# Two-layer decoder trunk with PEER: head 5 scored for all four tiles in a row, and the attention pairs of a stage in eight consecutive slots

### What does this kernel compute?

```python
for i in range(DEPTH):                                   # DEPTH = 2
    if i % 2 == 0:
        h = h + stick_breaking_attention(rmsnorm(h, sb_norm[j]), sb_w_qkv[j], sb_w_o[j])
    else:
        h = h + sliding_window_attention(rmsnorm(h, sw_norm[j]), sw_w_qkv[j], ...)
    h = h + peer(rmsnorm(h, ffn_norm[i]), peer_w_query[i], peer_sub_keys[i], peer_u[i], peer_v[i])

def peer(...):
    q = (xt @ w_query).reshape(T, PEER_HEADS, 2, PEER_HALF)
    sc = jnp.einsum('thpc,hpnc->thpn', q, sub_keys)
    top_s, top_i = lax.top_k(sc, PEER_TOPK)              # 16 of 128 keys for each half
    ...                                                  # 16 of the 16 x 16 pairs: expert, gate
    h = jnp.einsum('cd,chkd->chk', xc, expert_u[ec])     # rows of peer_u, 4 KB each
    coef = gc * jax.nn.gelu(h)
    return jnp.einsum('chk,chkd->cd', coef, expert_v[ec])  # rows of peer_v
```

### What does the change do?

Head 5 joins heads 6 and 7 in running half 0 and half 1 one behind the other, so its weights stay for both. The pairs of a stage stand in eight slots in a row: 1 to 8, 22 to 29 and 34 to 41. Layer 1's turns, slots 30 and 42, are now slots in which a job is scored, and it is the job that needs this norm; its scoring is put behind the norm in that slot. Stages 2 and 3 project keys for pair 4 in a slot that follows another pair, so this is put behind the add of that pair.

```diff
-NORM_SLOTS = {2: 19, 3: 33}
-PAIR_SLOTS = {1: [1, 2, 4, 5, 7, 8, 9, 10], 2: [20, 21, 22, 23, 25, 26, 27, 28], 3: [34, 35, 36, 37, 39, 40, 41, 42]}
-TURN_SLOTS = {1: 11, 2: 29, 3: 43}
-
-
-ORDER = [(hd, 0) for hd in range(6)] + [(6, 0), (6, 1), (7, 0), (7, 1)] + [(hd, 1) for hd in range(6)]
+NORM_SLOTS = {2: 21, 3: 33}
+PAIR_SLOTS = {1: list(range(1, 9)), 2: list(range(22, 30)), 3: list(range(34, 42))}
+TURN_SLOTS = {1: 9, 2: 30, 3: 42}
+
+
+ORDER = ([(hd, 0) for hd in range(5)] + [(hd, half) for hd in range(5, 8) for half in range(2)]
+         + [(hd, 1) for hd in range(5)])
@@ TensorE, slot(n)
                 if before is None:
-                    if i is None and job is not None:
+                    if i is None and job is not None and turned is None:
                         start_score(job)
...
                 if i is None:
-                    if job is not None:
+                    if job is not None and turned is None:
                         if before is not None:
                             start_score(job)
                         v_rows(2, 4)
...
-                    v_rows(6, TOPK)
+                    if job is not None and turned is not None:
+                        v_rows(6, 8)
+                        pe.wait_ge(xT_ready, 2 * NT * (2 * turned + 2))
+                        start_score(job)
+                        v_rows(8, 10)
+                        peer_query(job, 1)
+                        v_rows(10, 12)
+                        peer_scores(job)
+                        v_rows(12, 13)
+                        pe.wait_ge(scores_ready, job + 1)
+                        v_rows(13, TOPK)
+                    else:
+                        v_rows(6, TOPK)
...
                     if i % GROUP == 0:
+                        if before is not None:
+                            project_k1(p, i)
                         project_v1(p, i)
```

### Where does the old version spend its time?

One profiled execution on the slowest core, in us unless ns is written; L12 is line 12 of the kernel. 1 busy time (PEld: TensorE's weight loads), 2 busy tenths in 40 slices (PEclk: granted clock), 3 DMA queues, 4 the chain that ended last, 5 costly groups with the idle time before them and its releaser, 6 DMA issues.

```text
span 3088.8 us, 31035 instructions
## 1 busy us (share of the span) xinstructions
PE 2448.1 (79%) x9168; PEld 1046.9 (34%) x9168; DVE 2326.1 (75%) x5659; ACT 632.9 (20%) x2156; POOL 1968.6 (64%) x2114
## 2 busy tenths in 40 slices
PE   8958888987777787888877877887777777777777
PEld 6645343543222243333322333433322212222211
DVE  2387878778777778888877778878877777777774
ACT  2323131332110222222310222132211011110111
POOL 1146766667777666576567656666677766667775
PEclk9979998999999998899999989999999999999999
DMA  9989999999999999999999999999999999999998
GB/s 292 288 322 404 409 385 410 383 385 400 408 409 406 405 384 363 388 402 402 386 409 410 405 332 380 401 398 371 360 409 409 410 411 410 410 410 408 407 396 345
DMA packets 377556, 1198.35 MB, mean 388 GB/s; under 512 B 36912, under 2 KB 96816, under 8 KB 374832
## 3 DMA queue, kind: packets, MB, share of 16 engines
q0 software_dynamic: 294912, 1073.87, 88.4%
q1 hardware_dynamic: 82480, 122.51, 11.7%
HBM read 1179.46 MB, written 28.57 MB: 391 GB/s over the span
## 4 chain that ended last, share of the span: by engine, by line
PE 27%; DMA 27%; DVE 24%; POOL 10%; issue 9%; ACT 1%; SPq 0%; DVEq 0%; ACTq 0%; POOLq 0%
DMA u_ring<-in_peer_u,expert 19%; PE acc L1107 11%; DVE u_ring L1486 9%; DMA v_ring<-in_peer_v,row_expert 8%; POOL v_ring L561 5%; PE qk_bank L897 5%; POOL u_ring L561 5%; PE vo_bank L904 2%; DVE h L1494 1%; DVE h L1339 1%; PE vo_bank L1038 1%; DVE x_cur L1482 1%; PE z_bank L950 1%; PE t_bank L1027 1%; DVE top L1400 1%
## 5 line engine op out<-in xcount | busy, mean ns | idle before, releaser
L1107 PE MATMUL acc<-v_ring,weight 128*32 128x512 f32 x4096 | 1533.4, 635 | 373.4 <-DMA v_ring<-in_peer_v,row_expert 316.1
L1486 DVE CUSTOM_DVE_ANT_0 u_ring<-u_ring,x_cur 128x1024 f32<-128x1024 f32 x1024 | 1224.7, 1216 | 398.2 <-DMA u_ring<-in_peer_u,expert 383.2
L561 POOL DMA_INDIRECT v_ring<-in_peer_v,row_expert x1024 | 975.3, 952 | 612.4 <-PE acc L1107 345.1
L561 POOL DMA_INDIRECT u_ring<-in_peer_u,expert x1024 | 975.7, 953 | 359.0 <-issue 296.6
L1107 PEld LDWEIGHTS acc<-v_ring,weight 128*32 128x32 f32 x4096 | 332.0, 113 | 1360.4 <-DMA v_ring<-in_peer_v,row_expert 705.2
L897 PE MATMUL qk_bank<-xT,peer_w 128*128 128x256 f32 x992 | 228.5, 384 | 0.0
L754 ACT ACTIVATE weight<-row_mask,row_coef 128x32 f32<-128x32 f32 x1024 | 224.0, 307 | 2.2
L737 ACT ACTIVATE gelu_exp<-g 128x16 f32<-128x16 f32 x64 | 13.6, 213 | 941.6 <-DVE g L1503 941.6
L897 PEld LDWEIGHTS qk_bank<-xT,peer_w 128*128 128x128 f32 x992 | 185.1, 191 | 48.3 <-issue 25.2
L1494 DVE TENSOR_TENSOR h<-acc,h 128x512 f32<-128x512 f32 x128 | 81.9, 681 | 38.3 <-PE acc L1107 38.3
L557 POOL TENSOR_SCALAR_AFFINE_SELECT work<-work 128x128 f32<-128x128 f32 x32 | 13.8, 445 | 135.5 <-ACT work L649 135.1
(11 more groups left out here) (210 smaller groups left out, 2455.7 us busy)
## 6 DMA issues: line engine op xcount, KB each, us to landing
peer_w<-peer_laid SPq DMA_DIRECT2D x20, 1152.0 KB
u_ring<-in_peer_u,expert POOLq DMA_INDIRECT x1024, 13.4
v_ring<-in_peer_v,row_expert POOLq DMA_INDIRECT x1024, 13.3
peer_laid<-in_peer_w_query SPq DMA_DIRECT2D x10, 1024.0 KB, 7.3
wo<-in_sb_w_o SPq DMA_DIRECT2D x16, 512.0 KB
peer_w<-in_peer_w_query SPq DMA_DIRECT2D x8, 1024.0 KB
w_queries<-in_sw_w_qkv SPq DMA_DIRECT2D x4, 2048.0 KB, 33.1
wo<-in_sw_w_o SPq DMA_DIRECT2D x32, 256.0 KB, 7.4
```

What stands on the lines that cost most here:

```text
L561: pool.indirect_dma_start(ring[:, slot, :], None, table.rearrange("l e d -> (l e) d"), bass.IndirectOffsetOnAxis(ap=rows, axis=0), element ...
L1107: ins = pe.matmul(acc[c][g * GROUP_ROWS:(g + 1) * GROUP_ROWS, :], weight[:, octet_of(k), :], v_ring[:, k % SLOTS, c * BANK:(c + 1) * BANK] ...
L1486: dve.tensor_tensor_reduce(row, row, x_cur[:], 1.0, 0.0, ALU.mult, ALU.add, hid[:, n % 2, k:k + 1]).then_inc(u_slots_free, 1)
```

### How fast was the old version?

| | |
|---|---|
| median of 3 runs | 3099.13 us (3095.45 to 3099.38) |
| the profiled execution, its time and its span | 3090.89 us, 3088.8 us |
| PE, DVE, ACT, POOL busy | 79%, 75%, 20%, 64% of the span |
| moved by DMA | 1198.35 MB, mean 388 GB/s |
| of it by the gathers' queue | 1073.87 MB |
| granted TensorE clock, mean | 0.947 of full speed |
| chain that ended last | PE 27%, DMA 27%, DVE 24%, POOL 10%, issue 9% |

### What did the forecast say?

Gathers were taken to bound slots without attention, the chain through VectorE and TensorE slots with a pair. Lost rest slots 9.4 us, plus pair 4's 5, minus 6 for loads, gave about +8.5 us: 3108 us, range 3089 to 3124.

### What happened to the run time?

Slower: a run takes 0.88% more time than it did.

The changed kernel takes 3124.85 us (median of 4 runs, 3121.3 to 3135.0), the kernel before 3099.26 us in the runs beside it (3095.45 to 3101.65). The ratio is 1.0088, 95% interval 1.0075 to 1.01: slower by 0.88%, some 26 us. The profiled executions are 30 us apart (3121.3 and 3090.89 us).

What follows compares the result with a forecast made beforehand.

Steps and rivals of the forecast that it cites:

- what bounds a slot: Where the change acts: gathers bound a slot without attention, 41.0 us; the VectorE and TensorE chain bounds a pair's, 49.0 us.
- 2.5 us each: Pair 4 in stages 2 and 3: also carrying a scoring job and the previous pair's add costs 2.5 us each, 5 us.
- A pair slot behind another costs more than the first pair of a run: Four removed slots between pairs: 45.6 us pair slots become 49.0 us; 3.4 us in stage 3, about 9.4 us in all.
- 45.6 us for the first pair behind a slot without one: First pair after a pairless slot: cheaper at 45.6 us, because no output has to be added at its start.
- 6 us for the two loads of head 5 that fall away: Head 5's weights, loaded once a layer: saves 3.0 us per 1152 KB load in gather-bound slots, 6 us in all.
- The norm that shares its slot with the job that needs it stays hidden: Norm sharing a slot with a job: should stay hidden, as nobody needs those scores before the next slot; no cost added.
- The other side: Whole stages: transfers set the sum, late pair slots are paid back, only the two loads count; 3092 us, no separate chance.

### Why was the prediction wrong?

The prediction was 3108 us, range 3089 to 3124; measured were 3124.85 us. The direction was right, as was what bounds a slot: the gathers where there is no attention, the chain through VectorE and TensorE where there is. What one heavy slot costs was not.

The main cause of the outcome is pair 4 of stages 2 and 3. It projects keys, values and queries (three times 3.8 us), as otherwise only the first pair of a stage does. In the row its slot also scores a PEER job (8.6 us of TensorE) and begins with the output of the pair before it, and all of this stands ahead of its attention scores in TensorE's order. In stage 3 TensorE then makes these scores 45.4 us after the slot's start instead of 30.5 us, VectorE waits 5.10 us for the output and 10.75 us for the scores (3.11 us for the scores before), from the scores to the next slot it is 13.4 us as before (13.3), and the slot takes 57.6 and 58.8 us instead of 42.9 and 43.8 us: 15 us in each stage, about as much as the stages lost (13.4 and 17.2 us in the traces). Four runs show it. With only the pairs of these two stages put in a row, in the old order of heads, the slots took 58.2 and 58.9 us and the kernel 3122.72 us. With these pairs in a row that begins one slot later, where pair 4's slot scores no job, they took 47.2 and 49.9 us and the kernel 3098.23 us, the time of before. With the job but no pair ahead they took 49.4 and 49.7 us and the kernel 3112.51 us. And with seven eighths of the job's query matmuls taken out of these two slots of the changed kernel, they fell by 5.4 and 5.9 us for 6.2 us of work. A transfer is no rival in this slot: between its start and the scores TensorE's only waits are two for ScalarE, 0.56 and 0.87 us.

The steps of the prediction, one by one:

- "2.5 us each" for the scoring job and the add of the pair before that pair 4 takes on: this is the step that failed, and it was mis-sized. Together with the loss of a place behind a slot without a pair, which the prediction had at 2 to 3.4 us, it allowed 4.5 to 6 us for pair 4; measured were 14.7 and 15.0 us. Behind another pair the job alone made 10.4 and 8.9 us of that. The job was priced as if it would still find waiting time to hide in, as it does with the pairs that project queries alone: with pair 2 in stage 3, a slot with a job took 50.1 us and one without 49.5 us. Pair 4 behind another pair has no such time left. The trace of before had the price: the first pair of the stage, with the same projections and a job, took 49.5 and 49.8 us there, and pair 4 without a job 42.9 and 43.8 us. It also had the durations of TensorE's work in that slot (11.3 us of projections, 7.1 us for a job's two query halves, about 1.8 us for each stretch of one or two v rows).
- A pair slot behind another costs more than the first pair of a run, 2 us for each of three removed rest slots and 3.4 us for the fourth, 9.4 us in all, and a slot without a pair stays as it was. In pair 4's own slot this was too low: with pair 3 ahead and no job it took 4.3 and 6.1 us more than behind a slot without a pair. In the sum it was too high, as other slots gave time back. In stage 1 of the changed kernel the eight pairs took 4.8 us more, near the 4 us forecast, and the six slots without a pair up to slot 14 took 4.9 us less; with stage 1 alone in a row the kernel's time could not be told from before (ratio 1.0), nor could it with the rows of stages 2 and 3 one slot later (0.9993). The second run also took the job from the first pair, which gave back 6 to 7 us a stage, so it does not price the lost rest slots of stages 2 and 3 by themselves.
- 45.6 us for the first pair behind a slot without one: too high, because the 4.6 us between the start of a slot and its first add of an output came from stage 1. In stage 3 they are 6.4 us (2023.33 to 2029.73), and that slot took 43.8 us. It was pair 4's and had no job; the other slot of the kind, the first pair's, had one and took 49.8 us.
- 6 us for the two loads of head 5 that fall away: too high. With the new order the loads of the heads behind head 5 move to other slots, so that up to slot 19 there is one load fewer, seen as 3.4 us less in slots 15 to 19, and from there to slot 45 again one fewer, that of slot 40. Slot 40 is a pair's slot and bound by computing, and there the load's absence gives nothing: it takes 50.0 us with the new order and 50.0 us with the old order and the same rows.
- The norm that shares its slot with the job that needs it stays hidden: right to within 2 us. In stage 3 that slot and the one behind it took 86.7 us together; before, with the norm one slot ahead of the job, the two took 84.8 us, and 86.0 us in the run with stage 1 alone changed.
- The other side, that the transfers set the sum of a stage and a late slot is paid back by the next: so in stage 1, not in stages 2 and 3. The pairs behind pair 4 took 50.2, 50.0 and 49.3 us in stage 3, 4.0 us more than before, and the slots without a pair only 1.8 us less. In stage 2 the slots without a pair took 7.0 us less and the pairs behind pair 4 took 6.2 us more; no run says why.

What stays open: the parts seen one by one (24 us for stages 2 and 3, nothing for stage 1, 3.4 us saved by the loads) come to about 21 us and the whole to 25.6 us. The intervals of the runs (1.1 to 2.3 per mille to either side) cover the difference; no run splits it further. Of the profiled executions' 30 us, 3.0 us lie ahead of slot 1, where all kernels run the same work: 215.9 us before, 218.0 to 221.5 us in all other profiles.

### What carries over to other kernels?

In a pipeline of slots, where a job lands on every other one, list for each slot what the in-order engine must do before its first result that another engine waits for, and look at the heaviest slot, not at the mean. Two additions that cost 6 us each alone cost 15 us together, because the waiting time that hid part of the first is gone for the second. When work is moved so that its parity changes, look for the one iteration that does more than its siblings, and for a slot of the old trace that already has the new combination in part: beginning the same row one slot later was worth 24.5 us here. And a saved transfer pays only where its slot is bound by transfers; two loads of 1152 KB saved about one load's time.

### What did the runs show of the hardware?

TensorE's clock falls inside a pair's slot. After 5.47 us in which it waited for VectorE, the next four matmuls on v rows in the trace took 3.56 us; four of them took 1.91 us shortly afterwards. From the timeline of TensorE after the change:

```profile
2001.09 1.12 PE L1028 MATMUL t_bank<-ident,work 128*128 128x128 f32 x4 [5.47 <-DVE work L1428]
2002.13 3.56 PE L1108 MATMUL acc<-v_ring,weight 128*32 128x512 f32 x4
...
2006.64 1.91 PE L1108 MATMUL acc<-v_ring,weight 128*32 128x512 f32 x4
```

The busy times of that stretch give its granted clock as 0.51 of full speed, beside 1.00 in the 33 us in which TensorE worked through (the clock is the third number from the end):

```profile
1999.00:2005.70 6.70, 4.62 (x9) 1.33 (x10) 6.49 (x16) 1.72 (x6) 3.44 (x4) 0.51 0.99 388
1961.00:1994.00 33.00, 33.00 (x190) 21.47 (x190) 21.41 (x59) 8.31 (x20) 18.39 (x20) 1.00 0.94 337
```

The Trainium skill, TensorE: Matmul & The Clock Gate, Part 1, "What's actually happening", names two states, 1.2 and 2.4 GHz, of which the idle one is the slower; the two stretches agree (0.51 and 1.00 of full speed). Before, in pair 4's slot, the wait at the same place was 3.23 us and the clock stayed at 1.00. The length of the last wait does not tell it alone: in slot 39, pair 4's, of the run in which the rows of stages 2 and 3 begin one slot later, four matmuls on v rows took 2.93 us after a wait of 2.88 us, at a granted clock of 0.60 over the 3.9 us from the end of that wait.

The fall takes TensorE about 1.7 us (3.56 - 1.9). It is not owed to the job only, nor to the pair ahead only: pair 4's slot in stage 3 has it with the pair ahead alone (3.58 us after 5.46 us of waiting), with the job alone (3.62 us after 5.46 us) and with both. And it does not lengthen the slot by as much: from the scores to the next slot it is 13.4 us in all three and 13.3 us before, without the fall.
